# Pairing the attention score products of a streaming encoder layer inside its filler products

## The chip, the cores and the metric

One Trainium2 chip, all eight cores; every core runs the same program on its own prompt stream (4096 rows) and two of the sixteen sample streams. No core talks to another. The metric is the device time in microseconds of the slowest core.

## The reference, cut to what matters

One encoder layer of width 1024, three sublayers in a row: a SwiGLU of hidden width 2816, a mixer, and a second SwiGLU. The mixer is

```python
h = rms_norm(x, norm_g[2])
q, k, v, u, gv, ga, gb = jnp.split(h @ w_in, SPLIT_POINTS, axis=-1)
...
s = jnp.einsum('...qhgd,...khd->...hgqk', q, k).astype(jnp.float32) * (HEAD_DIM ** -0.5) + bias
p = jax.nn.softmax(jnp.concatenate([s, sink_col], axis=-1), axis=-1)[..., :-1]
attn = jnp.einsum('...hgqk,...khd->...qhgd', p.astype(v.dtype), v)
...
merged = jax.nn.sigmoid(ga) * (attn @ w_ba) + jax.nn.sigmoid(gb) * (gm @ w_bg)
x = x + rms_norm(merged @ w_o, norm_g[3])
```

Attention sees a window of 128 older rows and its own chunk of 64; it has 16 query heads of 64 and 2 key heads. `gm` is a gated product over 128 positions. Prompt and sample rows go through the same weights.

## The kernel before, in words

A core's prompt is cut into eight tiles of 512 rows. The work is a fixed list of stages. Three stages do the first SwiGLU for two tiles each, and a fourth does it for the seventh tile with the sample rows. Then, for each tile, comes a mixer stage and behind it a "star" stage that finishes a SwiGLU. The first products of that SwiGLU (gate and up, `FG` and `FU`) already stand inside the mixer; the star stage only multiplies by the down weights. So a mixer on TensorE is a long row of products of hidden width, and the attention is threaded through it. The last mixer takes the 32 sample rows along (`rider`), and a last SwiGLU stage ends the program.

The order inside a mixer is written out by hand in `middle_steps`, and all five engines walk the same list, each doing its part of each step. A **fill** is one output chunk of 128 columns of a projection: 8 matmuls 128x512 (line 649). The 64 fills of a mixer are four of `Q`, eight of `A` and of `B` (the two sigmoid gates), then 44 of `FG`, `FU`. The attention has 16 groups `g` of 128 queries by 4 heads. For each:

- `S`: TensorE makes the scores in 4 matmuls of 64 rows by 256 columns (line 805), into two banks, one pair for even and one for odd groups. VectorE adds the bias (line 1550, for half of the groups behind a short write of the sink, line 1544), and takes the row minimum (line 1555; scores are kept negated).
- `E`: ScalarE takes four exponentials with row sums (line 1201), and for an odd group one of the sink terms (line 1209); in groups 8 to 11 it also squares a tile of x for a coming norm (line 1126).
- `P`: the sync engine's queue (SP) transposes the probabilities by DMA (line 2180). Two buffers hold them before the transpose, so `E` of group g waits for the transpose of g - 2.
- `V`: for two groups together, TensorE multiplies by the values (16 matmuls 128x64, line 827), and VectorE divides (lines 1562, 1568). `T` transposes the result by DMA (line 2189). GpSimd adds the sink terms (lines 1801, 1809).
- `D`: 4 matmuls 128x128 of the gated product (line 835), then VectorE (line 1609) and GpSimd (line 1790); there are eight, among the early fills.

Fills and `D` share three PSUM banks in rotation (`rotation`, `rot_bank`, `rot_wait`): a step starts when the step three places ahead of it has been taken out of its bank, by ScalarE for `Q`, `A` and `B` (lines 1267, 1284, 1293), by VectorE for `D`, for `FU` (line 1683), and for `FG` after a tanh of ScalarE (lines 1301 and 1674). Weights come through a ring of six slots, loaded by SP (line 1934), whose queue also carries the transposes. In the first two mixers GpSimd converts further weights to bf16 by DMA (line 1766), one piece behind each `V` and, in the second mixer, two more at its end.

Of the kernel before, what the change touches and what calls it, by code (L numbers as in the profile page):

```python
# [15 lines left out]
D = 1024  # L16
# [21 lines left out]
class Marks:  # L38
# [6 lines left out]
    def up(self, name, *key, by=1):  # L45
        self.count[name] = self.count.get(name, 0) + by
        self.value[(name,) + key] = self.count[name]
        return by
# [86 lines left out]
STAGES = stage_list()  # L135
# [60 lines left out]
def middle_steps(st):  # L196

    fill = [("Q", c) for c in range(4, 8)] + [("A", c) for c in range(8)] + [("B", c) for c in range(8)]
    for j in range(11):
        fill += [("FG", 2 * j), ("FG", 2 * j + 1), ("FU", 2 * j), ("FU", 2 * j + 1)]  # L200
    out = [("W", 0), ("W", 1)] if st.t == 0 else []
    for g in range(16):
        out.append(("S", g))
        if g >= 4 and g % 2 == 0:
            out.append(("V", g // 2 - 2))
        n = 10 if g == 15 else 4 if g in (0, 1, 3, 5, 7, 8, 10, 12, 14) else 3
        for i in range(n):
            out.append(fill.pop(0))
            if i == 0 and g:
                out.append(("P", g - 1))  # L210
            if i == 1:
                out.append(("E", g))
                if g >= 5 and g % 2:
                    out.append(("T", (g - 5) // 2))
            if i < 2 and 1 <= g < 5:
                out.append(("D", 2 * (g - 1) + i))
            if g == 15:
                out += {2: [("V", 6)], 4: [("P", 15)], 5: [("T", 6)], 9: [("V", 7)]}.get(i, [])
    assert not fill
    out += [("G", 0), ("G", 1), ("T", 7)] + [("G", c) for c in range(2, 8)]  # L220
    if not st.rider:
        return out
    after = {("Q", 5): [("Qs", 2)], ("Q", 7): [("Qs", 3)], ("A", 2): [("Ss", 0)], ("A", 4): [("Es", 0)], ("A", 6): [("Ss", 1)],
             ("B", 0): [("Es", 1)], ("B", 2): [("Ps", 0)], ("B", 6): [("Vs", 0)], ("FG", 0): [("Ts", 0)], ("FU", 0): [("Ds", 0)],
             ("FU", 2): [("Rs", 0)]}
    for c in range(1, 8, 2):
        for kind in "ABG":
            after[(kind, c)] = [(kind + "s", c // 2)] + after.get((kind, c), [])
    return [x for step in out for x in [step] + after.get(step, [])]
# [5 lines left out]
def rotation(st):  # L235

    seq = early_steps(st) + [s for s in middle_steps(st) if s[0] in ROTATING]
    return {s: (i % 3, seq[i - 3] if i >= 3 else None) for i, s in enumerate(seq)}
# [25 lines left out]
def build_program(known=None):  # L264
# [42 lines left out]
    with ExitStack() as es:  # L307
# [128 lines left out]
        S = {name: es.enter_context(nc.semaphore("s_" + name)) for name in SEMS}  # L436
# [172 lines left out]
        def group_of(g):  # L609

            return g // 4, g % 4

        def key_lo(st, u):
            return 128 if st.t == 0 and u == 0 else 0
# [721 lines left out]
        def vector_program(e):  # L1336
# [198 lines left out]
            def scores(k, g):  # L1535
                p, u = group_of(g)
                lo = key_lo(STAGES[k], u)
                if g == 0:
                    w.wait_ge("ld", "bias")
                    w.wait_ge("ld", "sink")  # L1540
                if g >= 2:
                    w.wait_ge("expo", k, g - 2)
                if u < 2:
                    e.scalar_tensor_tensor(out=negS[:, g % 2, :, 256:257].rearrange("p h x -> p (h x)"),
                                           in0=nsink[:, 4 * p:4 * p + 4], scalar=1.0, in1=nsink[:, 4 * p:4 * p + 4],
                                           op0=ALU.mult, op1=ALU.min).then_inc(S["tta"], up("tta", k, "sink", g))
                w.wait_ge("score", k, g)
                b0 = SETS[k] ^ 1
                pair = ps[:, (4 * b0 + 2 * (g % 2)) * 512:(4 * b0 + 2 * (g % 2) + 2) * 512]
                e.tensor_tensor(out=negS[:, g % 2, :, lo:256].rearrange("p (c h) x -> p c h x", c=2),  # L1550
                                in0=pair.rearrange("p (h c x) -> p c h x", c=2, h=2)[:, :, :, lo:256],
                                in1=bias.rearrange("p (h c) x -> p c h x", h=2)[:, 2 * p:2 * p + 2, :, lo:256],
                                op=ALU.add).then_inc(S["tta"], up("tta", k, g))
                w.wait_ge("tta", k, g)
                e.tensor_reduce(out=nm[:, u, 4 * p:4 * p + 4], in_=negS[:, g % 2, :, lo:257], axis=mybir.AxisListType.X,  # L1555
                                op=ALU.min).then_inc(S["ttr"], up("ttr", k, g))
# [88 lines left out]
            def mixer(k):  # L1645
# [9 lines left out]
                for kind, i in middle_steps(st):  # L1655
                    if kind == "S":
                        scores(k, i)
                    elif kind == "V":
                        values(k, i)
                    elif kind == "D":  # L1660
                        gate_bias(k, i)
# [85 lines left out]
        def gpsimd_program(e):  # L1747
# [28 lines left out]
            def mixer(k):  # L1776
# [10 lines left out]
                for kind, i in middle_steps(st):  # L1787
# [5 lines left out]
                        rider_rows(k)  # L1793
                    elif kind == "Ds":
                        rider_gate(k)
                    elif kind == "S" and i % 2:
                        p, u = group_of(i - 1)
                        w.wait_ge("ttr", k, i)
                        if i >= 5:
# [4 lines left out]
                    elif kind == "V":  # L1804
                        p, u = group_of(2 * i)
# [455 lines left out]
```

## Time and profile before

| | |
|---|---|
| median of 3 runs | 2988.11 us (2984.44 to 3455.14) |
| the profiled execution | 3001.09 us, span of its slowest core 2999.6 us |
| spans of the eight cores | 2972.1 to 2999.6 us |
| TensorE matmul busy | 2918.3 us, 97% of the span |
| VectorE, ScalarE, GpSimd busy | 1384.8, 977.3, 288.9 us |

The profile shows one execution on its slowest core, core 3. A line number is that of the kernel printed above. "PE" is TensorE, "DVE" VectorE, "ACT" ScalarE, "POOL" GpSimd, and "SPq" the queue of the sync engine. An idle time in brackets is followed by what ended it.

### The profile page before, as it was taken

To read this page: it belongs to the slowest core of one execution; us is meant where nothing else is said; L and a number is where in the kernel's file an instruction comes from. 1 tells how busy PE (TensorE), PEld (TensorE's weight loads), DVE (VectorE), ACT (ScalarE), POOL (GpSimd) and SP (SyncE) were. 2 spreads that over 40 slices of the span, in tenths; PEclk is the share of its full clock that TensorE was granted. 3 is DMA by queue.
4 is the path that set the end of the run, shared out by engine and by line. 5 is a ranking of instruction groups with operands and counts; after the bars stand their busy time and mean duration, and the time that the engine had idled before them with its cause. 6 is when DMAs were issued, how large, how long until landed. Compare 5 with 4: busy or idle time off the path is not lost.

```text
span 2999.6 us, 48480 instructions; the slowest of 8 cores (2972.1 to 2999.6 us)
## 1 busy us (share of the span) xinstructions
PE 2918.3 (97%) x15972; PEld 1344.9 (45%) x15972; DVE 1384.8 (46%) x2463; ACT 977.3 (33%) x2518; POOL 288.9 (10%) x407
## 2 busy tenths in 40 slices
PE   6999999998999999989999999999999999999997
PEld 3444444443544444434444444444444444444453
DVE  3212223222345644744664564565475365456432
ACT  2212202201225325514523532541552452353221
POOL 1110120100001011010110101101101011020100
PEclk9999999999999999999999999999999999999999
DMA  9998999998888999999789779879878968867762
GB/s 188 224 174 199 228 161 207 201 197 162 263 237 200 220 244 249 221 214 284 182 195 268 209 189 261 229 186 236 256 184 223 276 177 219 239 150 183 214 202 94
DMA packets 515028, 633.29 MB, mean 211 GB/s; under 512 B 305296, under 2 KB 390912, under 8 KB 514656
## 3 DMA queue, kind: packets, MB, share of 16 engines
q1 hardware_dynamic: 413264, 578.01, 72.2%
q0 software_dynamic: 101520, 52.17, 15.9%
q8 instruction: 135, 2.21, 0.3%
q14 instruction: 109, 0.89, 0.1%
HBM read 548.23 MB, written 104.78 MB: 218 GB/s over the span
## 4 chain that ended last, share of the span: by engine, by line
PE 86%; DMA 6%; SPq 3%; issue 2%; DVE 2%; ACT 1%; DVEq 0%; POOL 0%; ACTq 0%; POOLq 0%
PE ps L649 53%; PE ps L752 18%; PE ps L1073 4%; PE ps L1031 4%; PE ps L912 4%; DMA ring<-wsc 2%; SPq L1914 2%; PE ps L805 1%; DMA hbuf<-area 1%; PE ps L827 1%; DMA ring<-f1g 1%; ACT area L1201 1%; DMA x<-xp 1%; DVE sgt L1550 1%; DMA ring<-f1u 1%
## 5 line engine op out<-in xcount | busy, mean ns | idle before, releaser
L649 PE MATMUL ps<-hT,ring 128*128 128x512 bf16 x7264 | 1633.2, 380 | 26.2 <-DMA ring<-wsc 16.7
L649 PEld LDWEIGHTS ps<-hT,ring 128*128 128x128 bf16 x7264 | 689.7, 98 | 837.6 <-issue 56.4
L752 PE MATMUL ps<-ring,area 128*128 128x512 bf16 x2904 | 630.6, 379 | 3.4 <-DVE area L1399 1.1
L752 PEld LDWEIGHTS ps<-ring,area 128*128 128x128 bf16 x2904 | 283.0, 98 | 348.3 <-issue 9.6
L1144 ACT ACTIVATE junk<-ps 128x512 bf16<-128x512 f32 (+1 forms) x198 | 117.1, 599 | 826.6 <-PE ps L752 484.5
L1447 DVE TENSOR_TENSOR area<-ps,sgt 128x512 bf16<-128x512 f32 x220 | 125.1, 588 | 417.0 <-PE ps L649 370.8
L1201 ACT ACTIVATE area<-sgt,nm 128x256 bf16<-128x256 f32 (+1 forms) x512 | 251.2, 493 | 106.8 <-DVE nm L1555 104.9
L1153 ACT ACTIVATE sgt<-ps 128x512 f32<-128x512 f32 x220 | 108.3, 515 | 443.9 <-PE ps L649 420.5
L1399 DVE TENSOR_TENSOR post<-ps,gpoF 128x512 f32<-128x512 f32 x104 | 68.2, 686 | 387.5 <-ACT junk L1144 387.5
L1550 DVE TENSOR_TENSOR sgt<-ps,x 128x1024 f32<-128x1024 f32 (+1 forms) x128 | 154.0, 1203 | 182.3 <-PE ps L805 182.3
L649 PE MATMUL ps<-area,ring 128*128 128x512 bf16 x864 | 199.7, 385 | 0.0
L1674 DVE SCALAR_TENSOR_TENSOR post<-post,ps 128x512 f32<-128x512 f32 x176 | 120.5, 685 | 162.6 <-ACT post L1301 162.2
L1301 ACT ACTIVATE post<-ps 128x512 f32<-128x512 f32 x176 | 104.2, 592 | 225.5 <-PE ps L649 220.3
L1555 DVE TENSOR_REDUCE nm<-sgt 128x4 f32<-128x1028 f32 (+1 forms) x128 | 154.5, 1207 | 13.2
L1683 DVE SCALAR_TENSOR_TENSOR area<-post,ps 128x512 bf16<-128x512 f32 x176 | 118.0, 683 | 46.5 <-PE ps L649 46.2
L1414 DVE SCALAR_TENSOR_TENSOR x<-post,rpost,x 128x1024 f32<-128x1024 f32 x80 | 98.4, 1280 | 75.6 <-DMA x<-x2d 60.4
L649 PEld LDWEIGHTS ps<-area,ring 128*128 128x128 bf16 x864 | 84.8, 99 | 102.7 <-issue 5.5
L1801 POOL TENSOR_TENSOR dsk<-nm,sink 128x8 f32<-128x8 f32 x64 | 12.7, 199 | 1214.1 <-DVE nm L1555 1214.1
L1126 ACT ACTIVATE junk<-x 128x1024 bf16<-128x1024 f32 x96 | 101.0, 1052 | 87.3 <-DVE x L1414 46.5
L1073 PE MATMUL ps<-ring,area 128*128 128x512 bf16 x512 | 112.3, 379 | 0.0
L912 PE MATMUL ps<-ring,hT 128*128 128x512 bf16 x512 | 112.3, 379 | 0.0
L1031 PE MATMUL ps<-area,ring 128*128 128x512 bf16 x512 | 112.3, 379 | 0.0
(180 smaller groups left out, 1857.6 us busy)
## 6 DMA issues: line engine op xcount, KB each, us to landing
ring<-wsc SPq DMA_DIRECT2D x660, 512.0 KB, 5.0
x<-x1d SPq DMA_DIRECT2D x16, 2048.0 KB, 11.5
x<-xp SPq DMA_DIRECT2D x13, 2048.0 KB, 18.2
wsc<-ring SPq DMA_DIRECT2D x33, 512.0 KB, 10.9
x2d<-x SPq DMA_DIRECT2D x32, 512.0 KB, 6.5
yp<-x SPq DMA_DIRECT2D x32, 512.0 KB, 5.1
x1d<-x SPq DMA_DIRECT2D x28, 512.0 KB, 12.9
x<-x2d SPq DMA_DIRECT2D x7, 2048.0 KB, 13.5
```

Source lines behind the costliest of these rows:

```text
L649: ins = e.matmul(out=out, lhsT=ring[:, slot, kc * 256 + lc * 128:kc * 256 + (lc + 1) * 128], rhs=rhs_of(kc), start=(kc == 0), stop=(kc == 7))
L752: ins = e.matmul(out=down_bank(k, i, half, tt), lhsT=actsp[:, fc * 64:fc * 64 + 128] if tl.sample else act[:, fc, tt * 128:tt * 128 + 128] ...
L912: ins = e.matmul(out=out, lhsT=hT[:, kc, tt * 128:(tt + 1) * 128], rhs=ring[:, slot, kcl * 512:(kcl + 1) * 512], start=(kc == 0), stop=(kc ...
L1031: ins = e.matmul(out=bank(k, 1, c % 4), lhsT=ring[:, slot, kc * 256 + (c % 2) * 128:kc * 256 + (c % 2 + 1) * 128], rhs=AT[:, kc, :], start ...
L1073: ins = e.matmul(out=down_bank(k, i, half, tt), lhsT=mTsp[:, kc * 64:kc * 64 + 128] if i else mT[:, kc, tt * 128:tt * 128 + 128], rhs=ring ...
L1144: e.activation(out=out[:tl.P, :], in_=down_bank(k, i, half, tt)[:tl.P, :], func=AF.Square, accum_out=pss[:tl.P, half, c:c + 1]).then_inc(S ...
L1201: ins = e.activation(out=Pb[:, g % 2, h4 * 256 + lo:(h4 + 1) * 256], in_=negS[:, g % 2, h4, lo:256], func=AF.Exp, scale=-1.0, bias=nm[:, u ...
L1447: e.tensor_tensor(out=out, in0=up_at, in1=sg, op=ALU.mult).then_inc(S["act"], up("act", k, i, fc))
L1550: e.tensor_tensor(out=negS[:, g % 2, :, lo:256].rearrange("p (c h) x -> p c h x", c=2), in0=pair.rearrange("p (h c x) -> p c h x", c=2, h= ...
L1555: e.tensor_reduce(out=nm[:, u, 4 * p:4 * p + 4], in_=negS[:, g % 2, :, lo:257], axis=mybir.AxisListType.X, op=ALU.min).then_inc(S["ttr"], ...
L1674: e.scalar_tensor_tensor(out=t2b[:, i % 4, :], in0=t2b[:, i % 4, :], scalar=1.0, in1=rot_bank(k, (kind, i)), op0=ALU.add, op1=ALU.mult).th ...
L1683: e.scalar_tensor_tensor(out=actx[:, i, :], in0=t2b[:, i % 4, :], scalar=0.5, in1=rot_bank(k, (kind, i)), op0=ALU.mult, op1=ALU.mult).then ...
```

## The change

The list of `middle_steps` is written in eight windows instead of sixteen. Each window `h` begins with the scores of two groups, `S(2h)` and `S(2h+1)`, one directly behind the other, then `V(h-2)`, and then 7 fills (8 in the first window, 14 in the last). VectorE's minimum gets a step of its own, `N`: that of the even group stands behind `V`, that of the odd group behind the second fill. `E` of the even group stands behind the second fill, `E` of the odd group behind the fourth. `P` stands behind the fourth and the last (in the last window the seventh) fill. VectorE's part of `V` gets the step `O`, behind the third fill, and `T` stands behind the fifth. The eight `D` stand behind fills five to eight of window 0 and four to seven of window 1. In the last window `V(6)` comes behind the seventh fill and `V(7)` behind the last. The number of instructions stays what it was.

```diff
-    for g in range(16):
-        out.append(("S", g))
-        if g >= 4 and g % 2 == 0:
-            out.append(("V", g // 2 - 2))
-        n = 10 if g == 15 else 4 if g in (0, 1, 3, 5, 7, 8, 10, 12, 14) else 3
-        for i in range(n):
+    for h in range(8):
+        out += [("S", 2 * h), ("S", 2 * h + 1)]
+        if h >= 2:
+            out.append(("V", h - 2))
+        out.append(("N", 2 * h))
+        for i in range(14 if h == 7 else 8 if h == 0 else 7):
             out.append(fill.pop(0))
-            if i == 0 and g:
-                out.append(("P", g - 1))
-            if i == 1:
-                out.append(("E", g))
-                if g >= 5 and g % 2:
-                    out.append(("T", (g - 5) // 2))
-            if i < 2 and 1 <= g < 5:
-                out.append(("D", 2 * (g - 1) + i))
-            if g == 15:
-                out += {2: [("V", 6)], 4: [("P", 15)], 5: [("T", 6)], 9: [("V", 7)]}.get(i, [])
+            out += {1: [("N", 2 * h + 1), ("E", 2 * h)], 3: [("E", 2 * h + 1), ("P", 2 * h)],
+                    6: [("P", 2 * h + 1)]}.get(i, [])
+            if h >= 2 and i == 2:
+                out.append(("O", h - 2))
+            if h >= 2 and i == 4:
+                out.append(("T", h - 2))
+            if h == 0 and i >= 4:
+                out.append(("D", i - 4))
+            if h == 1 and 3 <= i < 7:
+                out.append(("D", i + 1))
+            if h == 7:
+                out += {6: [("V", 6)], 7: [("O", 6)], 9: [("T", 6)], 13: [("V", 7), ("O", 7)]}.get(i, [])
...
+
+            def minima(k, g):
+                p, u = group_of(g)
+                lo = key_lo(STAGES[k], u)
                 w.wait_ge("tta", k, g)
                 e.tensor_reduce(out=nm[:, u, 4 * p:4 * p + 4], in_=negS[:, g % 2, :, lo:257], axis=mybir.AxisListType.X,
                                 op=ALU.min).then_inc(S["ttr"], up("ttr", k, g))
...
                     if kind == "S":
                         scores(k, i)
-                    elif kind == "V":
+                    elif kind == "N":
+                        minima(k, i)
+                    elif kind == "O":
                         values(k, i)
...
-                    elif kind == "S" and i % 2:
+                    elif kind == "N" and i % 2:
                         p, u = group_of(i - 1)
                         w.wait_ge("ttr", k, i)
```

The first three pieces are the shared list and VectorE's part; the last is GpSimd's, whose sum of minimum and sink now stands at `N` of the odd group.

## Rows read from the trace of the kernel before

**Rows 1.** The page: busy us, share of the span and instructions of each engine.

```profile
PE 2918.3 (97%) x15972; PEld 1344.9 (45%) x15972; DVE 1384.8 (46%) x2463; ACT 977.3 (33%) x2518; POOL 288.9 (10%) x407
```

**Rows 2.** Waits of TensorE, whole span: us in total, times, longest us.

```profile
PE ps L649 <- DMA ring<-wsc: 16.7, 3, 9.6
...
PE ps L827 <- DMA hbuf<-area: 12.4, 2, 9.3
PE ps L649 <- DVE area L1683: 5.1, 9, 1.1
```

**Rows 3.** Timeline of TensorE around one score group: start us, us, what.

```profile
1436.84 0.38 PE L649 MATMUL ps<-hT,ring 128*128 128x512 bf16 x1
1437.15 0.28 PE L805 MATMUL ps<-kbd,area 64*128 64x256 bf16 x2
...
1437.15 0.39 PE L805 MATMUL ps<-kbd,area 64*128 64x256 bf16 x4
1437.47 0.39 PE L649 MATMUL ps<-hT,ring 128*128 128x512 bf16 x1
```

**Rows 4.** Chain of the second mixer, 1226 to 1240 us: start us, us, what.

```profile
1232.37 0.32 PE ps L805 x4
1232.70 0.57 PE ps L827 x16
1233.27 6.91 PE ps L649 x32
```

**Rows 5.** Timeline, third mixer: VectorE behind group 14, then TensorE at the wait.

```profile
1514.84 1.22 DVE L1550 TENSOR_TENSOR sgt<-ps,x 128x1024 f32<-128x1024 f32 x1
1516.16 1.22 DVE L1555 TENSOR_REDUCE nm<-sgt 128x4 f32<-128x1028 f32 x1
1517.30 0.19 DVE L1562 RECIPROCAL rden<-dsum 128x8 f32<-128x8 f32 x1
...
1518.35 1.27 DVE L1683 SCALAR_TENSOR_TENSOR area<-post,ps 128x512 bf16<-128x512 f32 x2
...
1519.17 0.38 PE L649 MATMUL ps<-hT,ring 128*128 128x512 bf16 x1 [0.52 <-DVE area L1683]
```

**Rows 6.** The chain of the whole span in order of time: start us, us, what.

```profile
1024.49 12.86 DMA hbuf<-area
...
1276.15 19.14 DMA hbuf<-area
```

**Rows 7.** Timeline of GpSimd at the end of the second mixer.

```profile
1272.50 0.71 POOL L1766 DMA_DIRECT2D wsc<-f2d  x1 [0.32 <-issue]
...
1275.99 2.16 POOL L1766 DMA_DIRECT2D wsc<-f2d  x3 [0.31 <-issue]
```

**Rows 8.** Stretches of core 3: us, busy PE, PEld, DVE, ACT, POOL, PEclk, DMA share, GB/s.

```profile
1035.00:1045.00 10.00, 7.51 (x34) 3.30 (x35) 3.68 (x18) 0.00 (x0) 0.29 (x1) 0.83 0.79 197
...
1295.00:1305.00 10.00, 9.58 (x39) 4.07 (x40) 5.08 (x17) 0.00 (x0) 0.29 (x1) 0.70 0.96 226
```

**Rows 9.** Landing of DMAs, us from issue: all of L2180, then L1934 from 1280 to 1300.

```profile
DMA to landing us min/median/max: 3.8/4.5/19.1
DMA to landing us min/median/max: 14.6/15.9/18.4
```

**Rows 10.** Timeline of ScalarE and (L835) TensorE, start of the third mixer.

```profile
1420.02 0.60 ACT L1267 ACTIVATE area<-ps 128x512 bf16<-128x512 f32 x1 [1.13 <-PE ps L649]
1420.63 1.28 ACT L1201 ACT_TABLE_LOAD   x1
1421.93 0.51 ACT L1201 ACTIVATE area<-sgt,nm 128x256 bf16<-128x256 f32 x1
...
1423.91 1.05 ACT L1267 ACTIVATE area<-ps 128x512 bf16<-128x512 f32 x2
...
1425.63 0.60 ACT L1284 ACTIVATE area<-ps 128x512 f16<-128x512 f32 x1 [0.67 <-PE ps L649]
...
1425.37 0.39 PE L835 MATMUL ps<-wsT,area 128*128 128x128 bf16 x4
```

## The prediction

> **What bounds the kernel now.** I read the page first: TensorE is busy for 97% of the span, no other engine for half of it [rows 1]. So the time is the sum of what stands in TensorE's queue plus what it waits for, and an edit of the order can only change two things: what a product costs because of its neighbours, and the waits. Next the list of TensorE's waits: apart from weight loads it waits for transposed probabilities in front of `V` (12.4 us in two waits, the longest 9.3), and nine times about half a microsecond for the eviction of an up product on VectorE, 5.1 us in all [rows 2]. Every step below is therefore priced in TensorE's own time.
>
> **Change 1, the scores themselves.** A fill's matmuls start 0.216 us apart (6.91 us for 32) [rows 4]. The last one before a score group starts at 1436.84, so the next product could start at 1437.05. The scores start at 1437.15: 0.10 us are lost on the way in. The second half of the four starts 0.12 us behind the first (the two last 0.28 us together, the four 0.39), and the next fill starts at 1437.47, which is 0.20 us behind that half [rows 3]. A half streams 256 columns, half of a fill matmul's 512, so 0.108 us of the 0.20 is work and about 0.10 is lost on the way out. Alone, a group takes 0.10 + 0.12 + 0.20 = 0.42 us. Where `V` follows, the scores take 0.33 to the start of `V` [rows 4], the same way out, so `V` changes nothing in this. Two groups in a row: 0.10 + 3 x 0.12 + 0.20 = 0.66 instead of 0.84. Saved 0.18 us a pair; 64 pairs in eight mixers: **-11.5 us**. Bounds: no row shows two groups in a row. If the engine empties between them as it does beside a fill, nothing is saved; if the second pair's weights go in at once, it is the 0.18. I take the upper end, since the two halves inside a group are the nearest row and show no such gap.
>
> The Trainium skill's page "TensorEngine Tiling (Array Packing)", section Key Properties, says that a change of tiling mode drains the engine and that different tiles of one mode load and multiply in parallel. By that rule both groups of a pair, being in the 64-row mode, pay the drain once, and the sum would be the same as above.
>
> **Change 2, the wait behind group 14.** Today VectorE does in a row: the add (1514.84), the minimum (1516.16), the reciprocal (1517.30), the division, and only then takes the up product out of its bank (1518.35 for 0.68 us); TensorE starts 0.14 us later, 0.52 us idle [rows 5]. A start-to-start loss is 0.16 us more than an idle, as a matmul lasts 0.38 and the next starts after 0.216. The nine waits are 5.1 us [rows 2], and eight of them, one a mixer, are about 0.68 from start to start, one rather more: about 6 us. In the new list the division (`O`) stands behind the third fill and the second minimum behind the second. In front of the first fill's eviction are two adds and one minimum. I lay this out for window 4, the tightest. Time 0 is the end of the last fill ahead. That fill is an `FG`: tanh from 0.26 (a bank is read 0.26 after the next product starts, 1425.37 to 1425.63 [rows 10]) to 0.86, then VectorE from 0.96, pitch 0.60. The adds start at 1.63 and 2.84, a minimum at 3.97, each holding VectorE 1.14 (1516.16 to 1517.30 [rows 5]) plus 0.07 for the sink, the eviction at 5.11 and its end at 5.79. TensorE: 0.66 + 0.48 for `V` + three fills of 1.73 = 6.32, when the bank is wanted; with the release of 0.14 that leaves 0.39 us spare. The other windows have 0.5 to 1 us. So all eight waits go and none comes: **-6.0 us**; if this is wrong see the slow rival. The squares of groups 8 to 11 make ScalarE late for the fifth fill (tanh at 12 instead of 10), but its bank is wanted at 14.3.
>
> **Change 3, a new wait in window 0.** Here `E(0)` and `E(1)` stand behind the second and the fourth fill; before, two more fills were between them. Time 0 is the end of the last early fill, and the first fill ends at 0.66 + 1.73 = 2.39. ScalarE evicts the second fill at 4.37 and, 0.61 behind (1420.02 to 1420.63), loads a table for 1.30 us; the four exponentials end 1.98 after 1421.93, and two evictions follow at 0.49 each [rows 10]. This puts them at 8.26 and 8.75, `E(1)` at 9.24 to 11.22, a short exponential to 11.3, and the eviction of fill five (ready at 9.55) at 11.4 to 12.0. `D(1)` wants that bank at 0.66 + 5 x 1.73 + 0.22 + 1.73 = 11.24 and gets it at 12.1: a wait of 0.87 us. In six mixers 5.2 us. In the first mixer VectorE is still busy with tables when the scores come, so `E(0)` starts about a microsecond later: I take 1.5 us. In the last the samples' products between the fills cover it. Together **+6.7 us**. Bounds: 0 if ScalarE is ahead of this, 13 if it doubles. In window 1 the same chain (no table load) leaves 0.3 us for `D(6)`, in nearly the same place, so nothing is added.
>
> The Trainium skill's page "ScalarE: Activation LUTs", section What ACT_TABLE_LOAD costs, adds a drain of about 1.38 us to the load of 1.28. Here the exponential starts 1.30 us behind the start of the load [rows 10], so the trace doesn't show it; with it the wait would be 2.2 us a mixer and the sum 11 us worse. The measurement decides.
>
> **Change 4, `P(15)` in front of `V(7)`.** In the first two mixers the conversions of GpSimd share the DMA engines. The last transpose was issued at 1276.15 and landed after 19.14 us, in the first mixer after 12.86 [rows 6], against a median of 4.5 over all [rows 9]. GpSimd had issued one conversion 3.7 us ahead and three together with it [rows 7]. Today five fills (8.6 us) stand between the issue and `V(7)`. In the new list seven fills and `V(6)` do: 12.1 + 0.5 = 12.6 us, so 3.9 us more cover. First mixer: the wait (12.4 - 9.3 = 3.1) goes, with it the low clock behind it: 0.83 over 10 us is 1.7 us lost; 4.8 together. Second mixer: the wait of 9.3 to 9.5 and a clock of 0.70 over 10 us (3.0 us lost) [rows 8] are 12.5. With the same landing 5.5 would stay. But the last three conversions hang on `O(6)`, now one fill behind `P(15)`, so the transpose goes ahead of them, and I expect it in some 13 us. What is late next: the weight loads issued just behind took 14.6 to 18.4 us [rows 9], and the ring covers five pieces of two fills, 17.3 us. I leave 3 us there. **-14.4 us** for this execution. Ends: -4.8 - 3.9 = -8.7 (landing and low clock as before, less the cover), and -17.3.
>
> SP's queue: `P(2h)` is passed by then (its exponentials end near 7.5, the step is reached at 8.0), `T` finds `O` done (9.1 against 9.8), so no weight load waits behind them. `E` of the odd group waits for the transpose issued 8 us earlier, median landing 4.5 [rows 9]. The moved `S(1)` and `S(13)` carry three small loads of the last mixer past a few weight loads; they cost nothing unless a weight load comes 10 us late. GpSimd has most of its time free.
>
> **The sum.** -11.5 - 6.0 + 6.7 - 14.4 = -25.2: the profiled execution would go from 3001.1 to 2976. It lies 13 us above the median of the runs, and I take part of that excess to be this core's long wait in front of `V(7)`; of change 4 the median run then gives 11.4. Sum -22: 2988.1 to **2966 us**.
>
> **Rivals.** (a) *The transposes gain only their cover.* The DMA engines have the same work, so the wait shrinks by 3.9 us at most in each mixer or comes back as a wait for weights. For it: the weight loads were as late as the transpose [rows 9]. Change 4 gives 4: -10.8 - 4 = 2973. (b) *The pair saves nothing*, the engine empties between groups: -22 + 11.5, 2978. The trace would show 0.3 us between the first scores of the two. (c) *VectorE becomes the bound of each window*, the slow side: two adds, a minimum and an eviction stand in a block of 4.8 us in front of the first fill's release, with 0.39 to 1 us spare. If the adds or tanh come 0.8 us later than I laid out beyond the spare time, windows 3 to 7 of eight mixers wait 40 x 0.8 = 32 us: 2998. It beats the whole gain from 0.55 us a window on. Against it: the durations are all rows, and VectorE is busy only 46% of the span. (d) *ScalarE's drain* as above: 2977.
>
> **Chances.** The sum 0.55, with its own range 2954 to 2976; (a) 0.17; (b) 0.08; (c) 0.12; (d) 0.03; something else 0.05. The range from 2953 to 2990 takes in the first, (a), (b) and (d) and the small end of (c). A change under 2% (60 us) can't be told from none here by the bound used: no case reaches it, so "same" is 0.97, with 0.01 faster and 0.02 slower.
>
> **What would show it.** In the profile after: eight scores in one row of line 805, and 0.66 us instead of 0.84; no wait of line 649 for line 1683; instead a wait of 0.7 us for line 1267 or 1284 at the second `D` of a mixer; the wait of line 827 under 4 us and fewer low slices of the clock. The prediction is wrong if line 649 waits in the windows for line 1674 or 1683, or if the weight loads' waits grow by more than 5 us.

## The result, and the profile after

| | before | after |
|---|---|---|
| median | 2990.65 us (10 runs) | 2961.1 us (2959.0 to 3516.56, 10 runs) |
| ratio, with its 95% interval | | 0.990 (0.9888 to 0.9911) |
| profiled execution | 3001.1 us | 2960.5 us |
| spans of the eight cores | 2972.1 to 2999.6 us | 2946.7 to 2959.0 us |
| granted clock of the cores | 0.993 to 0.996 | 0.997 to 0.998 |

By the ratio the change takes off 29.9 us, between 26.6 and 33.5 by the interval. I had forecast 2966 us, a gain of 22, in a range of 2953 to 2990. Of all 20 runs some were executions in which one half of the chip ran at a lower clock, which is why both kernels have a highest time near 3500 us; they take no part in a ratio.

The slowest core is now core 4. After the change line 651 is the fill, 807 the scores, 829 the values, 837 the gated product `D`; VectorE has 1552 (add), 1561 (minimum), 1682 and 1691 (evictions of the gate and up products); ScalarE 1203 (exponential), 1269 and 1286 (evictions), 1303 (tanh); SP 2188 (transpose of probabilities), 1942 (weights); GpSimd 1774 (conversion).

First the page: busy us, share of the span and instructions of each engine. It answers to [rows 1].

```profile
PE 2896.5 (98%) x15972; PEld 1353.4 (46%) x15972; DVE 1370.9 (46%) x2463; ACT 973.2 (33%) x2518; POOL 290.4 (10%) x407
```

TensorE issues as many instructions as before and is busy for 21.8 us less. That isn't less work. The busy time of the scores' own line falls from 49.7 to 38.7 us, and the granted clock was not low behind the first two mixers (the rows are further down). The waits of TensorE over the whole span (us in total, times, longest us) answer to [rows 2].

```profile
PE ps L651 <- DMA ring<-wsc: 6.4, 6, 2.4
...
PE ps L837 <- ACT area L1286: 3.7, 6, 0.7
...
PE ps L651 <- DVE post L1682: 2.1, 2, 1.3
...
PE ps L829 <- DMA hbuf<-area: 0.9, 1, 0.9
...
PE ps L651 <- DVE area L1691: 0.2, 1, 0.2
```

So the 5.1 us for the up products' eviction are 0.2, the 12.4 us in front of the values 0.9, and a wait that was not there, line 837 for line 1286, costs 3.7 idle. These three are places that the prediction names. A fourth it did not expect: twice TensorE waits for line 1682, the eviction of a gate product, 2.1 us together; more on it below. The 16.7 us for weights are 6.4, but 12.8 of the one and 3.5 of the other stand ahead of the first mixer, in code that is the same.

**The pair.** Timeline of TensorE, core 3, around the scores of two groups (start us, us, what), against [rows 3].

```profile
1856.14 0.81 PE L651 MATMUL ps<-hT,ring 128*128 128x512 bf16 x3
1856.89 0.61 PE L807 MATMUL ps<-kbd,area 64*128 64x256 bf16 x8
1857.43 0.39 PE L651 MATMUL ps<-hT,ring 128*128 128x512 bf16 x1
```

Eight scores stand in one row. The last of the three fill matmuls starts at 1856.14 + 2 x 0.216 = 1856.57, so the next product could start at 1856.79; the next fill starts at 1857.43. The eight cost 0.64 us where two groups alone cost 0.84; inside the row the halves follow each other by 0.109 us, which is just their columns, with no gap between the two groups. 0.20 us a pair are saved.

**The new wait.** Timeline of TensorE, core 4, in window 0 of a mixer, and ScalarE beside it (in brackets the idle time before, and what ended it), against [rows 10].

```profile
1873.24 0.39 PE L837 MATMUL ps<-wsT,area 128*128 128x128 bf16 x4
1873.46 1.89 PE L651 MATMUL ps<-hT,ring 128*128 128x512 bf16 x8
1875.95 0.38 PE L837 MATMUL ps<-wsT,area 128*128 128x128 bf16 x4 [0.60 <-ACT area L1286]
```

```profile
1868.32 0.60 ACT L1269 ACTIVATE area<-ps 128x512 bf16<-128x512 f32 x1 [1.13 <-PE ps L651]
1868.93 1.28 ACT L1203 ACT_TABLE_LOAD   x1
1870.23 0.51 ACT L1203 ACTIVATE area<-sgt,nm 128x256 bf16<-128x256 f32 x1
...
1872.21 1.05 ACT L1269 ACTIVATE area<-ps 128x512 bf16<-128x512 f32 x2
1873.16 0.50 ACT L1203 ACTIVATE area<-sgt,nm 128x256 bf16<-128x256 f32 x1
...
1875.13 0.20 ACT L1211 ACTIVATE esx<-dsk 128x8 f32<-128x8 f32 x1
1875.23 1.06 ACT L1286 ACTIVATE area<-ps 128x512 f16<-128x512 f32 x2
```

This is the sequence of the prediction: a table load, four exponentials, two evictions, four exponentials and a short one, and only then the eviction (1875.23) for which the second `D` waits. From start to start TensorE loses 0.765 us, in each of mixers three to seven; in the first mixer it is 0.63 and 0.82, together 1.45, and in the last nothing. In the second mixer this core doesn't lose it either (one core of the eight does).

**VectorE's block.** Timeline of VectorE in window 4, core 4, and the row of TensorE over the same time.

```profile
1921.13 0.69 DVE L1682 SCALAR_TENSOR_TENSOR post<-post,ps 128x512 f32<-128x512 f32 x1 [1.71 <-ACT post L1303]
...
1921.81 1.22 DVE L1552 TENSOR_TENSOR sgt<-ps,x 128x1024 f32<-128x1024 f32 x1
...
1923.01 1.22 DVE L1552 TENSOR_TENSOR sgt<-ps,x 128x1024 f32<-128x1024 f32 x1
1924.14 1.22 DVE L1561 TENSOR_REDUCE nm<-sgt 128x4 f32<-128x1028 f32 x1
1925.28 0.68 DVE L1682 SCALAR_TENSOR_TENSOR post<-post,ps 128x512 f32<-128x512 f32 x1
```

```profile
1921.23 9.01 PE L651 MATMUL ps<-hT,ring 128*128 128x512 bf16 x41
```

The block runs as laid out: two adds and a minimum, and the next eviction (1925.28) starts 4.15 us behind the one before (1921.13). TensorE's row over the same time is unbroken.

**A wait for the gate product, in the first two mixers.** The prediction gave this as a sign of being wrong, if VectorE's block were too long. Core 4, second mixer: a transpose of probabilities in the chain, then ScalarE, VectorE and TensorE.

```profile
1212.14 10.22 DMA hbuf<-area
```

```profile
1222.50 0.51 ACT L1203 ACTIVATE area<-sgt,nm 128x256 bf16<-128x256 f32 x1 [2.64 <-DMA hbuf<-area]
...
1226.30 1.28 DVE L1682 SCALAR_TENSOR_TENSOR post<-post,ps 128x512 f32<-128x512 f32 x2 [5.28 <-ACT post L1303]
...
1227.13 3.18 PE L651 MATMUL ps<-hT,ring 128*128 128x512 bf16 x14 [1.27 <-DVE post L1682]
```

VectorE isn't late by its own work here, it sat idle for 5.28 us. The transpose took 10.22 us, the exponentials waited for its buffer, the tanh queued behind them came late, and the eviction after it. Seven of the eight cores have such waits in the first mixer and three in the second, 0.5 to 1.7 us each; the kernel before has none on any core. They are part of the 2 us by which the first two mixers stay longer than the others in the table below.

**The end of the second mixer.** SP's queue, GpSimd, and the time from issue to landing of the last transpose, core 4, against [rows 6, 7].

```profile
1252.76 2.37 SPq L2188 DMA_TRANSPOSE hbuf<-area  x1
```

```profile
1257.24 2.16 POOL L1774 DMA_DIRECT2D wsc<-f2d  x3 [0.31 <-issue]
```

```profile
DMA to landing us min/median/max: 7.9/7.9/7.9
```

The transpose is issued 4.5 us ahead of the last three conversions and lands after 7.9 us, where it took 19.14 when it was issued with them. On all eight cores it is 3.5 to 4.5 us ahead and lands in 7.5 to 9.1 us; before, it took 14.0 to 19.1. In the first mixer, with one conversion behind it, six cores have 6.9 to 8.5 us, but cores 4 and 7 have 12.6 and 13.6, and wait 0.9 and 1.6 us for it; what makes these two late isn't shown. Stretches of core 4 (us, busy time of PE, PEld, DVE, ACT, POOL, then PEclk, DMA share, GB/s), behind the ends of the first and the second mixer, where [rows 8] had 0.83 and 0.70:

```profile
1035.00:1045.00 10.00, 10.00 (x48) 4.55 (x47) 5.01 (x7) 0.00 (x0) 0.68 (x1) 1.00 0.71 167
1295.00:1305.00 10.00, 10.00 (x48) 4.55 (x47) 2.77 (x4) 3.00 (x9) 1.03 (x1) 1.00 0.98 270
```

**Mixer by mixer.** The first product with the ring's weights of each mixer (line 912 before, 914 after) is a mark that can be read on each core. The table gives the median over the eight cores: when the first mixer's comes, the distances from one mixer to the next, and the rest, in us.

```
            first  1->2   2->3   3->4  4->5  5->6  6->7  7->8  rest
before      868.2  246.3  252.3  241.1 241.1 241.1 241.1 243.7 410.1
after       862.5  241.6  241.5  239.5 239.5 239.5 239.5 241.6 407.5
```

An undisturbed mixer costs 1.65 us less, the first two 4.7 and 10.8 us less. All code in front of the first mixer is the same in both kernels, yet its length differs by 5.7 us here, and lies between 862 and 873 us in the profiled executions below. In the one of before, core 3 waited 9.6 and 3.2 us for weights there. So the 40.6 us between the two profiled executions are not all the change's, and mixers are compared below by their own distances.

### The profile page after: what moved, and what is told of

It is laid out like the page before. It is cut to its first block, busy times and chain, and to the rows that moved or that the text cites. A ratio compares the mean times of both kernels' runs of the same rounds, so it can differ in the third digit from the quotient of the medians.

```text
span 2959.0 us, 48478 instructions; the slowest of 8 cores (2946.7 to 2959.0 us)
## 1 busy us (share of the span) xinstructions
PE 2896.5 (98%) x15972; PEld 1353.4 (46%) x15972; DVE 1370.9 (46%) x2463; ACT 973.2 (33%) x2518; POOL 290.4 (10%) x407
## 4 chain that ended last, share of the span: by engine, by line
PE 88%; DMA 7%; ACT 2%; SPq 1%; DVE 1%; issue 1%; DVEq 0%; ACTq 0%; POOL 0%; POOLq 0%
PE ps L651 52%; PE ps L754 20%; PE ps L1075 4%; PE ps L1033 4%; PE ps L914 4%; DMA ring<-wsc 3%; DMA ring<-f1u 2%; PE ps L829 1%; DMA hbuf<-area 1%; PE ps L807 1%; ACT area L1203 1%; DMA yp<-x 1%; DMA x<-xp 1%; PE ps L700 1%; DVE x L1416 1%
## 5 line engine op out<-in xcount | busy, mean ns | idle before, releaser
L651 PE MATMUL ps<-hT,ring 128*128 128x512 bf16 x7264 | 1614.8, 379 | 15.4 <-DMA ring<-wsc 6.4
L1303 ACT ACTIVATE post<-ps 128x512 f32<-128x512 f32 x176 | 103.2, 591 | 238.7 <-PE ps L651 238.6
L1416 DVE SCALAR_TENSOR_TENSOR x<-post,rpost,x 128x1024 f32<-128x1024 f32 x80 | 98.4, 1280 | 79.2 <-DMA x<-x2d 65.1
L1809 POOL TENSOR_TENSOR dsk<-nm,sink 128x8 f32<-128x8 f32 x64 | 12.7, 199 | 1123.4 <-DVE nm L1561 1123.4
## 6 DMA issues: line engine op xcount, KB each, us to landing
x<-xp SPq DMA_DIRECT2D x13, 2048.0 KB, 17.3
```

Of the source, the lines that this page charges most:

```text
L651: ins = e.matmul(out=out, lhsT=ring[:, slot, kc * 256 + lc * 128:kc * 256 + (lc + 1) * 128], rhs=rhs_of(kc), start=(kc == 0), stop=(kc == 7))
L1416: e.scalar_tensor_tensor(out=x_of(k, i, tt, "res")[:P, :], in0=post_of(k, i, tt)[:P, :], scalar=rpost[:P, c:c + 1], in1=x_of(k, i, tt, "re ...
```

## The experiments

Each kernel was run beside the one before on the same chip; ratios are to that one. Where a kernel starts from the one after, 0.990 is what it is to be held against.

**1. The pair split** (from after).

```diff
-        out += [("S", 2 * h), ("S", 2 * h + 1)]
+        out.append(("S", 2 * h))
...
             out.append(fill.pop(0))
+            if i == 0:
+                out.append(("S", 2 * h + 1))
```

> The kernel after with the odd group's scores put behind the first fill of their window, and nothing else moved. Theory (the tiling switch): a group alone pays the way in and out again, 0.42 us each instead of 0.64 for the pair, so 64 x 0.20 = 12.8 us are given back: about 2974 us, 0.994 of the kernel before. Rival (the gain is all in where the vector work stands, the pair itself saves nothing): the time of the kernel after, 2961 us, 0.990.

Measured: 2979.3 and 2983.0 us against a median of 3000.3; with two runs there is no interval. That is a ratio of 0.9936, 11 us more than after's 0.990 on this median; I had expected 0.994. A steady mixer (any but the first two and the last) takes 241.2 us, 1.7 more than after, which is 8 x 0.20 and 0.1. The pair is worth 13.8 us in eight mixers by this, and 12.8 by the rows. The second mixer takes 246.1 us, 4.6 more than after; the 2.9 beyond the pair's are not explained.

**2. The division ahead of the first fill's eviction** (from after): VectorE's part of `V` directly behind the first minimum.

```diff
-            if h >= 2 and i == 2:
-                out.append(("O", h - 2))
...
         out.append(("N", 2 * h))
+        if h >= 2:
+            out.append(("O", h - 2))
```

> The kernel after with the division of the values put back ahead of the first fill's eviction on VectorE. Theory (TensorE waits when the block in front of that eviction passes its spare time): the reciprocal and the division hold VectorE 1.04 us against 0.39 to 1 us spare, so the waits for the up or gate product come back, 0.65 us in window 4 and up to 0.5 in windows 3, 5, 6 and 7, some 1.5 us a mixer, 12 us in all: about 2973 us, 0.994. Rival (VectorE has room everywhere, those waits had another cause): 2961 us, 0.990.

Measured: ratio 0.9954 (0.9937 to 0.997). A steady mixer takes 241.4 to 241.7 us, 1.9 to 2.2 more than after.

**3. Both minima in one block** (from after).

```diff
-        out.append(("N", 2 * h))
+        out += [("N", 2 * h), ("N", 2 * h + 1)]
...
-            out += {1: [("N", 2 * h + 1), ("E", 2 * h)],
+            out += {1: [("E", 2 * h)],
```

> The kernel after with both minima directly behind the two adds, ahead of the first two evictions. Theory: one more minimum, 1.14 us, ahead of the first eviction, so 0.75 us of wait in window 4 and up to 0.6 in windows 3, 5, 6 and 7, about 2 us a mixer: 2961 + 17 = 2978 us, 0.996. Rival (the spread is not needed, the pair alone makes the gain): 2961 us, 0.990.

Measured: ratio 0.9966 (0.9951 to 0.9981). A steady mixer takes 242.0 us, 2.5 more. TensorE's waits over three mixers (1380 to 2100 us) of experiment 2 and of experiment 3:

```profile
PE ps L651 <- DVE area L1691: 2.2, 6, 0.7
...
PE ps L651 <- DVE post L1682: 1.7, 3, 0.6
```

```profile
PE ps L651 <- DVE area L1691: 3.2, 6, 0.8
PE ps L651 <- DVE post L1682: 2.0, 3, 0.7
```

Two waits a mixer for line 1691 and one for line 1682 have come in. So the work behind a pair has to be spread: with either piece put back into the block a steady mixer is longer than the 241.1 us of the kernel before. This is rival (c) made true, and it shows how near it was: a reciprocal and a division, 1.1 us of work, are enough to cross the spare.

**4. The last transpose two fills later** (from after): the cover of the kernel before, but the place ahead of the conversions is kept.

```diff
-                    6: [("P", 2 * h + 1)]}.get(i, [])
+                    8 if h == 7 else 6: [("P", 2 * h + 1)]}.get(i, [])
```

> The kernel after with the last transpose of the probabilities issued two fills later, so that it has five fills of cover in front of the last value product as in the kernel before, but in the second mixer still ahead of the three conversions, by about 1 us instead of 4.5. Theory A (its place before the conversions decides how long it takes): it lands after about 8 us in the second mixer and no wait comes back there, 2961 us. Theory B (the cover of 12.6 us decides, or the conversions catch it anyway): it lands after 13 us or more, with waits of 3 to 9 us in each of the first two mixers, and the lower clock behind them: 2967 to 2974 us.

Measured: ratio 0.9912 (0.9887 to 0.9937). The first two distances are 240.8 and 241.0, as short as after's. SP, GpSimd and the landing, core 2:

```profile
1259.29 1.30 SPq L2188 DMA_TRANSPOSE hbuf<-area  x1
```

```profile
1261.05 2.16 POOL L1774 DMA_DIRECT2D wsc<-f2d  x3 [0.31 <-issue]
```

```profile
DMA to landing us min/median/max: 6.9/6.9/6.9
```

On all eight cores the transpose goes 1.8 us ahead of the three conversions, lands in 5.9 to 10.6 us and is waited for by 0.7 us at most. In the second mixer the two fills of cover were not what removed the wait; the order was. In the first mixer it goes 1.7 us ahead of the one conversion and lands in 5.8 to 12.5 us; there one core waits 2.7 us, less than the two fills (3.5 us) that were taken from its cover.

**5. The second `E` one fill later in window 0** (from after), so that the eviction which the second `D` wants comes ahead of it.

```diff
-                    3: [("E", 2 * h + 1), ("P", 2 * h)],
+                    3: [("E", 2 * h + 1)] * (h > 0) + [("P", 2 * h)],
...
+            if h == 0 and i == 4:
+                out.append(("E", 1))
```

> The kernel after with the exponentials of group 1 put one fill later in window 0, behind the eviction of the fifth fill. Theory (ScalarE's row of table load, eight exponentials and two evictions makes TensorE wait 0.76 us at the second gate product): the wait goes in the first seven mixers, 6 x 0.76 + about 1 in the first one: 2961 - 6 = 2955 us, 0.988 of the kernel before. Rival (the wait only moves, to the third gate product or to the next pair): 2961 us, 0.990.

Measured: ratio 0.9891 (0.9874 to 0.9909), median 2957.1 against 2989.6. Of the `D` line's waits for ScalarE one of 0.5 us is left, in the first mixer. A steady mixer takes 238.7 us, 0.77 less than after: the wait of 0.765, all of it. It is the fastest version here in the steady mixers, but the second mixer did not get shorter (242.1 us against 241.5), and over the whole program its ratio and that of after lie inside each other's intervals.

**6. Conversions moved to the front of the mixer** (from before).

```diff
-                        if k == FIRST_M + 2 or k == FIRST_M and i:
-                            convert_some(1)
-                if k == FIRST_M + 2:
-                    convert_some(2)
+                        if k == FIRST_M + 2:
+                            convert_some({0: 3, 1: 2, 7: 0}.get(i, 1))
+                        elif k == FIRST_M and i < 7:
+                            convert_some(1)
```

> The kernel before, with the weight conversions of the first two mixers issued earlier: none behind the last value step and none at the end of the second mixer, but three, two and one behind its first value steps. Theory (the long wait in front of the last value product is the conversions issued together with the last transpose): both waits go, 3 and 6 to 9 us, with 2 to 5 us of lower clock: 2990 - 12 = 2978 us, 0.996. Rival (the DMA engines are full there anyway, or the earlier conversions delay other transposes and weights as much): 2990 us, 1.000.

Measured: ratio 1.0009 (0.9972 to 1.0047), no gain. In the first mixer, where one conversion was just taken from the end and put at `V(0)`, the distance falls from 246.3 to 241.2 us. In the second it grows from 252.3 to 257.0. GpSimd and SP near `V(0)` and `V(1)` of the second mixer, core 0, the landing of the first of the two transposes, and TensorE's wait:

```profile
1173.62 2.15 POOL L1766 DMA_DIRECT2D wsc<-f2d  x3
...
1185.13 2.25 POOL L1766 DMA_DIRECT2D wsc<-f2d  x3 [0.31 <-issue]
```

```profile
1177.92 2.52 SPq L2180 DMA_TRANSPOSE hbuf<-area  x1
...
1182.40 11.95 SPq L2180 DMA_TRANSPOSE hbuf<-area  x1
```

```profile
DMA to landing us min/median/max: 18.3/18.3/18.3
```

```profile
PE ps L827 <- DMA hbuf<-area: 7.0, 1, 7.0
```

Both transposes are issued behind the first bunch of three conversions, the last of which lands only at 1195.4. The first, 3 us behind the bunch, takes 18.3 us and lands at 1196.2, and TensorE's wait of 7.0 us ends with it. SP is busy with the issue of the second for 11.95 us (2.37 in the rows of after), and it lands after 23.75 us, by the chain. So the conversions took the wait with them to their new place. I had taken the early windows to have room for them; they have none.

**7. Experiments 5 and 6 together** (from after).

> The kernel after with both: group 1's exponentials one fill later and the conversions earlier. If both causes are right and add up, the wait at the second gate product goes (6 us) and what is left of 1 to 2 us each in the first two mixers in front of the last value product and at weight loads: 2961 - 8 = 2953 us, 0.9875 of the kernel before. If the conversions cost elsewhere what they save: 2955 us or more.

Measured: ratio 0.9963 (0.9946 to 0.9979). First distances 240.1 and 256.8 us, the others 238.7: experiment 5 gives what it gave, and the second mixer loses 15 us. My expectation of 2953 missed by 26, for the same reason as in experiment 6.

**8. The last conversions behind `V(7)`** (from before): GpSimd issues what it had at `V(7)` and at the mixer's end only when the last values product is done.

```diff
-                        if k == FIRST_M + 2 or k == FIRST_M and i:
+                        if i < 7 and (k == FIRST_M + 2 or k == FIRST_M and i):
                             convert_some(1)
-                if k == FIRST_M + 2:
-                    convert_some(2)
...
                     w.wait_ge("pv", k, 15)
...
+                    convert_some({FIRST_M: 1, FIRST_M + 2: 3}.get(k, 0))
```

> The kernel before with the conversions that GpSimd issues beside the last transpose of the probabilities (one in the first mixer, three in the second) held back until the last value product is done. Theory (a transpose issued together with or behind a bunch of conversions lands 13 to 19 us later, and this alone makes the wait in front of the last value product): both waits go in the old order too, the first mixer falls from 246 to 242 us and the second from 252 to 242, 2990 - 14 = 2976 us, 0.995 of the kernel before. Rival (it is the conversions before them, or the sheer traffic of this stretch): 2990 us, 1.000. A third: the bunch then delays the transposes and weights behind it, 2985 us or more.

Measured: ratio 0.996 (0.9946 to 0.9973), 12 us (8 to 16 by the interval) with nothing else changed, close to the 12.2 us that the first two mixers lost to it. In which mixer they are gained isn't shown for this run.

**9. The last transpose two fills earlier** (from before): `P(15)` beside `V(6)`.

```diff
-                out += {2: [("V", 6)], 4: [("P", 15)], 5: [("T", 6)], 9: [("V", 7)]}.get(i, [])
+                out += {2: [("V", 6), ("P", 15)], 5: [("T", 6)], 9: [("V", 7)]}.get(i, [])
```

> The kernel before with only the last transpose of the probabilities issued two fills earlier, behind the third of ten fills. It then has seven fills of cover and goes ahead of the last conversions, as in the kernel after. Theory (its place ahead of the bunch): it lands in about 7 us, no wait in front of the last value product, 2990 - 14 = 2976 us, 0.995. Rival (only the cover counts): the second mixer keeps 5 to 6 us of wait, 2982 us, 0.9975.

Measured: ratio 0.9978 (0.9957 to 0.9998), 6.6 us by the ratio, but the first two distances are 242.4 and 243.9 us, 3.9 and 8.4 shorter than before. SP, GpSimd and the landing on core 7:

```profile
1257.66 1.97 SPq L2180 DMA_TRANSPOSE hbuf<-area  x1
```

```profile
1259.02 2.16 POOL L1766 DMA_DIRECT2D wsc<-f2d  x3 [0.31 <-issue]
```

```profile
DMA to landing us min/median/max: 10.8/10.8/10.8
```

The same, from the chain, and TensorE's wait on the slowest core, 6:

```profile
1262.22 1.38 SPq L2180 DMA_TRANSPOSE hbuf<-area  x1
```

```profile
1262.14 2.16 POOL L1766 DMA_DIRECT2D wsc<-f2d  x3 [0.31 <-issue]
```

```profile
1262.22 15.45 DMA hbuf<-area
```

```profile
PE ps L827 <- DMA hbuf<-area: 7.1, 3, 5.6
```

VectorE's part of `V(6)`, at the same place in the list, releases the conversions, so the lead is small and varies. On seven of the eight cores the transpose got ahead of the bunch, by 0.15 to 1.4 us, and landed in 9.1 to 12.7 us. On core 6 SP was busy with transposes of the attention result until 1262.07, the bunch went 0.1 us ahead, and the transpose took 15.45 us; this core is the slowest, and its time is the program's. My expectation took the lead and a landing in 7 us for sure on every core. So the run doesn't test cover alone; core 6 does, where it left 5.6 us of wait. The last transpose of the second mixer over the eight cores of each run, in us:

```
                          ahead of the three    landing        TensorE's wait for it
before                    -0.16 to -0.05        14.0 to 19.1   4.1 to 9.3
9, core 6                 -0.09                 15.4           5.6
9, the other seven         0.15 to 1.4           9.1 to 12.7   0 to 1.4
4                          1.76                  5.9 to 10.6   0 to 0.7
after                      3.5 to 4.5            7.5 to 9.1    0
```

**10. Conversions in twos** (experiment 5, and in the second mixer two conversions at each of `V(0)` to `V(2)`, then one each, none at `V(7)` and the end).

```diff
+                        if k == FIRST_M + 2:
+                            convert_some({0: 2, 1: 2, 2: 2, 7: 0}.get(i, 1))
+                        elif k == FIRST_M and i < 7:
+                            convert_some(1)
```

> The kernel after with group 1's exponentials one fill later, and the conversions of the second mixer as two behind each of the first three value steps, one behind the next four and none behind the last, so never three together. Theory (bunches of three are what hurts; 8 us of cover carries a bunch of two): the wait of 5 to 7 us that three conversions at once made there does not come, second mixer 240 us: 2955 us, 0.988. Rival (any conversion next to a transpose costs): second mixer above 245 us, 2961 us or more, 0.990.

Measured: ratio 0.9941 (0.9921 to 0.9961); the second mixer takes 254.7 us where experiment 5 has 242.1. GpSimd's conversions near `V(0)` and `V(1)` of the second mixer on core 0, then ScalarE's waits over this mixer and core, of this kernel and of experiment 5, and TensorE's of this kernel:

```profile
1170.80 1.42 POOL L1776 DMA_DIRECT2D wsc<-f2d  x2
...
1174.93 1.44 POOL L1776 DMA_DIRECT2D wsc<-f2d  x2 [0.31 <-issue]
```

```profile
ACT area L1205 <- DMA hbuf<-area: 17.2, 4, 10.4
```

```profile
ACT area L1205 <- DMA hbuf<-area: 2.4, 2, 1.9
```

```profile
PE ps L653 <- DVE post L1684: 6.2, 2, 4.8
```

The spread did not come about: GpSimd reaches `V(1)` 4 us behind `V(0)`, so four conversions stand together, and the transpose issued right behind them (1175.82) lands after 16.8 us. What a real pair costs isn't shown by this run. The wait takes another way here: `E` waits for the buffer that the transpose of group g - 2 still reads, up to 10.4 us; the tanh queued behind `E` is late, VectorE's eviction of the gate product with it, and TensorE waits for that. It is the way of the small waits in the first two mixers of the kernel after.

**11. Experiments 5 and 8 together** (from after).

> The kernel after with group 1's exponentials one fill later, and the last conversions of the first two mixers held back until the last value product is done. If they cost anything beside the last transposes, the second mixer falls from 241.5 us to 239.5: 2953 us, 0.9875. If they then stand in the way of the transposes of the attention result and of the weights, it stays at 242 or rises: 2956 us or more.

Measured: ratio 0.9909 (0.9876 to 0.9942) from two runs, distances 239.9 and 242.3 us, against 239.5 and 242.1 without the later conversions. Once the transpose goes ahead of the conversions, holding them back gives nothing.

The first two distances of all of them, and a steady one, in us:

```
from before:  unchanged 246.3 252.3 241.1 | 6: 241.2 257.0 241.1 | 9: 242.4 243.9 241.1
from after:   unchanged 241.6 241.5 239.5 | 1: 241.4 246.1 241.2 | 2: 242.1 242.4 241.5
              3: 241.5 242.9 242.0        | 4: 240.8 241.0 239.5 | 5: 239.5 242.1 238.7
              7: 240.1 256.8 238.7        | 10: 240.1 254.7 238.7 | 11: 239.9 242.3 238.7
```

## Why the prediction was right, and what was mis-sized

| term | predicted | measured |
|---|---|---|
| 1, pairs | -11.5 | -12.8 (64 x 0.20) |
| 2, waits for the up product's eviction | -6.0 | -6.0 (idle 5.1 to 0.2, and 0.16 us more for each of seven or eight) |
| 3, wait of the second `D` | +6.7 | +5.3 (5 x 0.765 + 1.45) |
| 4, last transposes | -11.4 (median run) | -12.2 |
| sum | -22 | -25.7 |

The first three terms lie within 1.4 us of the forecast each. Term 4 is measured as (246.3 - 241.6) + (252.3 - 241.5) - 2 x 1.65 on the medians of the cores. On core 3, the profiled one of before, it is about 20 us (245.8 to 240.8 and 258.9 to 240.65), beyond the 14.4 that I gave it and the 17.3 of its bound. Both are net of the new waits for the gate product.

**Term 1** was off by 0.02 us a pair: 0.64 instead of 0.66, since the halves follow by 0.109 and not 0.12. Rival (b), a gap of 0.3 us between the groups, is out by the row of eight and by experiment 1. The Trainium skill's page "TensorEngine Tiling (Array Packing)", section Key Properties, says that a change of tiling mode drains the engine; the trace agrees as far as a group's way in and out, 0.20 us together, is paid once for the pair.

**Term 2** held to the tenth, and so did the layout of the window: the block of VectorE stood where I put it. Experiments 2 and 3 show that the mechanism of rival (c) is real, with its point of decision about where I put the spare (0.39 us): 1.1 us more in the block brought three waits a mixer, up to 0.7 or 0.8 us each. But "none comes" was too strong. Line 651 does wait for line 1682 in windows of the first two mixers (2.1 us on core 4), which I had named as a sign that the prediction is wrong. The sign was meant for VectorE's block; the cause here is a transpose of 10.22 us that holds the exponentials. I had put this at nothing, with the median landing of 4.5 us, and that median isn't the one of the mixers with conversions.

**Term 3** was 0.77 us a mixer and not 0.87, as the eviction that `D` wants starts 6.91 us behind that of the second fill (1868.32 to 1875.23) and not the 7.03 that I laid out. It came in five of the six mixers for which I had it. In the last mixer it is absent, as said. Rival (d) is out: from the start of the table load to the exponential it is 1.30 us again (1868.93 to 1870.23), so the drain that the Trainium skill's page "ScalarE: Activation LUTs", section What ACT_TABLE_LOAD costs, adds isn't in this trace either. Experiment 5 took the term away and got it back to the hundredth.

**Term 4 is the one that was mis-sized.** The mechanism was the right one: the transpose goes ahead of the conversions. But I expected it "in some 13 us" and it landed in 7.9 (7.5 to 9.1 over the cores), and "I leave 3 us there" for the weight loads behind it was too much: in the first two mixers TensorE waits 1.0 us for weights. That 11.4 of the 14.4 hold for the median run was a judgement without rows; the 12.2 bear it out. Rival (a), cover alone, is out for the second mixer by experiment 4, which has the order without the added cover, and by experiment 8, which leaves the transpose and its cover where they were and takes the bunch away from them. Experiment 9 says nothing on it except on core 6. In the first mixer experiment 6 takes the one conversion away from an unchanged transpose, and the distance falls to 241.2 us, so the conversion is the cause there too. But being ahead of it is not enough on every core of that mixer: such transposes took up to 13.6 us, and there the added cover hid most of it.

The forecast time (2966 against 2961.1) is nearer than the forecast gain (22 against 29.9) partly by luck: it starts from 2988.1, the median of three runs, and that of ten is 2990.65. Of the 29.9 us the terms give 25.7. That is 0.9 us below the lower end of the interval (26.6 to 33.5), and no row gives the other 4 a place: the stages ahead of the first mixer, with unchanged code, are 5.7 us shorter here and vary by more than that from execution to execution, and the rest behind the last mark is 2.6 us shorter, of which some 1.7 would be the eighth mixer.

## What to carry to other kernels

When one engine is busy for 97% of the time, price an edit of its order in that engine's start-to-start times, then check what each release rests on: here 1.1 us moved into a block of 5 us turns a gain of 1.7 us a mixer into a loss of 0.3 to 0.9. A small transfer that something waits for should be issued ahead of a bunch of large ones, by 2 us and on every core, not by a race that one core of eight can lose; moving the bunch itself only moves the wait, unless the place has nothing behind it that waits for a transfer. Before reading such a test, look where the bunch really went: steps that are far apart in the list can be 4 us apart on the engine that issues. And compare stages by their own length: the whole program's profiled times differed by 40.6 us where the change gave 30.

## What the runs showed of the hardware

- A DMA transpose issued with or close behind converting transfers of GpSimd is slow: 14.0 to 19.1 us with three of them, 18.3 us when 3 us behind three, 16.8 us right behind four, against a median of 4.5 over all [rows 9]. Issued 1.8 us ahead of three it took 5.9 to 10.6 us, 3.5 to 4.5 us ahead 7.5 to 9.1. The lead isn't everything: beside a single conversion, 3.5 to 3.9 us ahead, two cores had 12.6 and 13.6 us. Why the queues act so on each other is open.
- Two groups of 64-row matmuls directly behind each other run at 0.109 us a half of 256 columns with no gap; the passage from and to 128-row matmuls costs 0.20 us together.
- The granted clock stayed at 1.00 in the stretches behind the first two mixers (core 4), where the waits ahead of them were 0.9 us and none; before, on core 3, behind waits of 3.0 and 9.3 us, it was 0.83 and 0.70 there [rows 8]. The cores' mean rose from 0.993 to 0.996 up to 0.997 and 0.998.
- The stages of unchanged code ahead of the first mixer took between 862 and 873 us (medians of the cores) in twelve profiled executions.
